# Sums of squares of five norms: pairs of feature tiles added by GpSimd ahead of TensorE

## The diff under test

In all five norms GpSimd adds the square of tile k + 4 to that of tile k, in place, for k = 0 to 3, and TensorE sums the four results, one per quarter of the bank, with no second matmul on top. Each addition starts when square k + 4 has been counted; each matmul waits for its addition. `norm_total` and ScalarE's part stay.

```diff
             def norm_quarters(n):
 
-                for k in range(KD):
-                    g = QUARTER * (k % 4)
-                    pe.wait_ge(S("sq"), sq_count(n) + k + 1)
-                    last = mm(PS[g:g + QUARTER, NORM_BANK[n], :], ones[:, 0:QUARTER], A[:, k, :], start=k < 4, stop=k >= 4)
+                for k in range(KD // 2):
+                    g = QUARTER * k
+                    pe.wait_ge(S("sq_two"), KD // 2 * GROUPED.index(n) + k + 1)
+                    last = mm(PS[g:g + QUARTER, NORM_BANK[n], :], ones[:, 0:QUARTER], A[:, k, :], start=True, stop=True)
                 last.then_inc(S("sq_used"), 1)
...
+            def squares_added(n):
+
+                for k in range(KD // 2):
+                    pool.wait_ge(S("sq"), sq_count(n) + KD // 2 + k + 1)
+                    nc.gpsimd.tensor_tensor(A[:, k, :], A[:, k, :], A[:, KD // 2 + k, :], ALU.add).then_inc(S("sq_two"), 1)
+
+            squares_added(2)
+            squares_added(3)
             for c in range(NT):
                 cols = slice(c * P, (c + 1) * P)
                 pool.wait_ge(S("d_eg"), c + 1)
...
                 nc.gpsimd.tensor_tensor(A[:, 20 + j, :], A[:, 20 + j, :], late_scale, ALU.mult).then_inc(S("wg"), 1)
+            for n in GROUPED[2:]:
+                squares_added(n)
```

## The computation

```python
def rmsnorm_2(x, g):
    xf = x.astype(jnp.float32)
    y = xf * lax.rsqrt(jnp.mean(xf * xf, axis=-1, keepdims=True) + EPS)
    return (y * g.astype(jnp.float32)).astype(x.dtype)
```

## Where the time went without the edit

| | us |
|---|---|
| median of 3 runs | 2251.28 (2250.45 to 2252.84) |
| profiled execution, its own time | 2256.58 |
| profiled execution, span | 2254.7 |
| granted TensorE clock, mean | 0.968 |

### Its profile

How to read it: one execution, slowest core, us unless ns; L and a number is a source line. 1 busy time by engine, 2 the same in 40 slices (tenths; PEclk the granted TensorE clock), 3 DMA queues, 4 the chain that set the end, 5 groups by cost and what they waited for, 6 DMA issues and landing times.

```text
span 2254.7 us, 27072 instructions
## 1 busy us (share of the span) xinstructions
PE 2099.3 (93%) x10510; PEld 1511.5 (67%) x10510; DVE 1184.5 (53%) x1763; ACT 771.6 (34%) x1336; POOL 87.1 (4%) x112
## 2 busy tenths in 40 slices
PE   7999999799787877699999999999999899999998
PEld 3888757533232222267786978888887787888887
DVE  4799857420000000268766438778425755877833
ACT  3322453333111111254672532224224654222423
POOL 0000000021100000000031000000000000000000
PEclk9999999899899999799997999999999999999999
DMA  9442214589999999712211123222223102232231
GB/s 400 188 161 100 75 75 187 221 330 425 407 399 428 428 426 426 311 38 75 75 38 39 38 75 112 78 108 102 90 108 122 65 5 108 75 112 95 92 112 75
DMA packets 33645, 384.70 MB, mean 171 GB/s; under 512 B 6896, under 2 KB 7168, under 8 KB 10768
## 3 DMA queue, kind: packets, MB, share of 16 engines
q1 hardware_dynamic: 27952, 374.95, 41.5%
q0 software_dynamic: 5600, 8.45, 1.0%
HBM read 380.75 MB, written 13.16 MB: 175 GB/s over the span
## 4 chain that ended last, share of the span: by engine, by line
PE 75%; DMA 13%; DVE 9%; ACT 2%; issue 1%; SPq 0%; POOL 0%; DVEq 0%; POOLq 0%; ACTq 0%
PE PS L702 19%; PE PS L703 18%; PE PS L704 18%; DMA A<-wexp 8%; PE PS L937 6%; DMA h<-wexp 4%; PE PS L987 3%; PE PS L1150 1%; DVE A L2062 1%; DVE A L2141 1%; PE PS L662 1%; PE PS L1382 1%; PE PS L1048 1%; PE PS L682 1%; DVE sm L2826 0%
## 5 line engine op out<-in xcount | busy, mean ns | idle before, releaser
L703 PE MATMUL PS<-h_r,w_hi_r 128*128 128x512 f32 (+1 forms) x1096 | 422.3, 385 | 0.0
L702 PE MATMUL PS<-h_hi_r,w_hi_r 128*128 128x512 f32 (+1 forms) x1032 | 410.0, 397 | 2.2 <-DVE h_r L2512 1.0
L704 PE MATMUL PS<-h_hi_r,ring_r 128*128 128x512 f32 (+1 forms) x1032 | 400.9, 388 | 0.0
L1690 ACT ACTIVATE w_hi_r<-ring 128x1024 fp32r<-128x1024 f32 x192 | 201.7, 1058 | 533.0 <-PE PS L704 317.4
L2493 DVE TENSOR_TENSOR ring_r<-ring,w_hi_r 128x1024 fp32r<-128x1024 f32 x192 | 233.9, 1222 | 284.0 <-ACT w_hi_r L1690 283.9
L703 PEld LDWEIGHTS PS<-h_r,w_hi_r 128*128 128x128 f32 x1096 | 206.6, 188 | 44.8 <-issue 4.5
L702 PEld LDWEIGHTS PS<-h_hi_r,w_hi_r 128*128 128x128 f32 x1032 | 194.3, 188 | 51.2 <-issue 7.7
L937 PE MATMUL PS<-A 128*64 128x512 f32 x768 | 185.2, 639 | 43.1 <-DMA A<-wexp 41.0
L704 PEld LDWEIGHTS PS<-h_hi_r,ring_r 128*128 128x128 f32 x1032 | 194.3, 188 | 40.0
L2486 DVE TENSOR_TENSOR A<-A,PS 128x512 f32<-128x512 f32 x12 | 8.2, 687 | 359.3 <-PE PS L937 359.3
L937 PEld LDWEIGHTS PS<-A 128*64 128x64 f32 x768 | 60.4, 147 | 164.0 <-issue 147.2
(11 more groups left out here) (511 smaller groups left out, 3267.3 us busy)
## 6 DMA issues: line engine op xcount, KB each, us to landing
A<-wexp SPq DMA_DIRECT2D x64, 2048.0 KB, 19.7
ring<-wall SPq DMA_DIRECT2D x63, 2048.0 KB, 7.8
ring<-wexp SPq DMA_DIRECT2D x16, 2048.0 KB, 25.1
h<-wexp SPq DMA_DIRECT2D x16, 2048.0 KB
A<-wada SPq DMA_DIRECT2D x12, 2048.0 KB, 14.9
x<-xt_in SPq DMA_DIRECT2D x2, 2048.0 KB, 10.4
A<-y_assignments SPq DMA_DIRECT2D x4, 1024.0 KB, 7.9
h_tokens<-A SPq DMA_DIRECT2D x4, 512.0 KB, 3.0
```

The costliest lines, as they stand in the source:

```text
L702: mm(out, w[0], x_[0], start=first, stop=False)
L703: mm(out, w[0], x_[1], start=False, stop=False)
L704: return mm(out, w[1], x_[0], start=False, stop=last_)
L1690: a_(w_hi_r[:, :, j * P:(j + 1) * P], ring[:, slot, :, j * P:(j + 1) * P], ACT.Copy).then_inc(S("w_hi"), 1)
```

## On the chip

Change in run time: +0.63%.

| | before | after |
|---|---|---|
| median of 4 runs, us | 2252.06 (2250.45 to 2253.23) | 2266.35 (2264.89 to 2268.58) |
| ratio after / before | | 1.0063, 95% interval 1.0051 to 1.0074 |
| profiled execution, span, us | 2254.7 | 2263.7 |

The kernel became slower by 14.3 us (2266.35 - 2252.06; the interval says 11.5 to 16.7). In the profiled executions the spans differ by 9.0 us only. The work ahead of the first norm, which the change does not touch, happened to be 4.0 us shorter in the one of after (first square at 964.49 in place of 968.50), and another 1.1 us less stood in the stretches around the norms, 1.0 of it in the products between the first square and TensorE's arrival at the first norm. So what follows counts inside each norm, from its first square to ScalarE's copy of the sums.

The account below looks back on a forecast made before the run. The prediction took in-order TensorE to bound the kernel around each norm. Its terms, +10.5 us (last three norms), +1.4 (second) and -1.0 (first), summed to +10.9 us: 2262 us, range 2257 to 2267.

Parts of the forecast that it names:

- The products move with the last addition, 3.5 us in each of the last three norms: Last three norms: four GpSimd additions end 3.5 us behind the old last square, delaying TensorE's products; 10.5 us lost in all.
- In the second norm the last addition ends 8.3 us behind the first square, and 1.4 us are lost: Second norm, squares from 984.74: last addition at 993.1, products go on about 994.1 instead of 992.65, losing 1.4 us.
- In the first norm the additions fit ahead of TensorE, and 0.96 us are saved: First norm, at 976.77: squares end long before TensorE comes, so additions fit ahead and halving the matmuls saves 0.96 us.
- The work behind gives none of it back: Behind the norms: the work is TensorE's own, so none of the lost time is recovered.
- The way to the other side: All norms: GpSimd overlaps additions at 0.52 us each, norms save matmuls or break even, about 2250 us; no separate chance given.

## Looking back

### Why the prediction came out as it did

The change had GpSimd add eight squares in pairs so that TensorE sums four tiles in each of five norms. The main cause of its 14.3 us is the one forecast: in each of the last three norms (ahead of the first feed-forward layer, of the attention's projections and of the second feed-forward layer) TensorE, which runs in order, stands and waits for GpSimd's four additions. They begin only behind the fifth square and take 4.93 us, so the last ends 3.45 us behind the last square: 10.4 of the 14.1 us that the norms lost. The four matmuls saved bring nothing there: in the kernel before TensorE went at the pace of the squares (in the norm ahead of the first feed-forward layer its 16 records took 3.82 us, in the first two norms, with all squares ready, 1.92), and the copy came 1.15 us behind the last square, as it now comes 1.18 to 1.71 behind the last addition. With the additions in these three norms alone the kernel took 2262.5 us against 2252.6; with VectorE in GpSimd's place (2.50 us for the four) 2255.1; with GpSimd again, but the squares in the order of the pairs, so that its additions began 1.56 us earlier, 2257.2.

**Direction and size.** 2262 us were forecast, 2257 to 2267; measured 2266.35. The forecast is 4.4 us short, and the result lies near the upper end of the range. Of the 4.4, 3.4 are the loss itself (+10.9 forecast, +14.3 measured); most of the rest is the kernel before, whose median was 2251.28 then and 2252.06 with one more run.

**The products move with the last addition, 3.5 us in each of the last three norms.** Right in mechanism and size for the additions: 3.45 us. The step took GpSimd's time from its multiplication of the same size, 1260 ns; in the changed kernel the additions had 1252 to 1288 where VectorE was quiet. The Trainium skill, GPSIMD Engine Reference, section 3.1, has GpSimd's two-input add 1.96 times as long as VectorE's at 2048 elements; here, at 512, it was 1266 against 685 ns, 1.85 times, so the traces come near to it.

**What was left out: the clock.** A TensorE that waits had been counted as losing its waiting time alone. In the changed kernel the granted clock fell right behind these waits, while the first matmuls of the norm ran, from 1.00 to 0.50, that is from 2.4 to 1.2 GHz. TensorE's windows of the changed kernel in the fifth norm (stretch, its length, TensorE busy, instructions, granted clock, share and GB/s of the DMA engines):

```profile
1890.00:1893.00 3.00, 0.75 (x4) 1.00 0.65 279
1893.00:1895.00 2.00, 1.50 (x3) 0.93 0.00 0
1895.00:1896.00 1.00, 1.00 (x3) 0.50 0.00 0
1896.00:1897.00 1.00, 1.00 (x4) 0.50 0.00 0
1897.00:1898.50 1.50, 1.50 (x3) 0.62 0.00 0
1898.50:1900.00 1.50, 1.50 (x7) 1.00 0.00 0
```

The clock was still low when the last matmuls ran, and the copy followed the last addition by 1.71 us. In the kernel before, at full clock, it followed the last square by 1.15. In the third and fourth norm the clock fell too (0.50 from 1335 to 1338 and from 1704 to 1707) but came back about when the last addition ended: 1.30 and 1.18 us. That is 0.15 + 0.03 + 0.56 = 0.7 us of the result. With the squares in the order of the pairs the clock stayed at 1.00 in the fifth norm, and the copy followed by 1.14 us. So the longest ways to the copy stand where the clock was still low; no run changed the clock and nothing else. Before the change the same stretch of the third norm (1331 to 1339) had 1.00 throughout, and TensorE was busy in every microsecond of it.

**In the second norm the last addition ends 8.3 us behind the first square, and 1.4 us are lost.** This is the term that was mis-sized most: 3.37 us were lost. The step priced the additions at 1.26 us, as if GpSimd were alone, though VectorE works in this stretch; in fact the last one ended 10.2 us behind the first square. The four took 1.73, 1.72, 1.28 and 2.25 us, 6.86 together and 1.9 more than the 4.93 of the late norms. The single instructions show the waiting: the fourth addition, in the changed kernel's timeline of GpSimd and VectorE, against VectorE's subtraction.

```profile
987.37 2.25 POOL L2976 TENSOR_TENSOR A<-A 128x512 f32<-128x512 f32 x1
...
986.69 1.81 DVE L2493 TENSOR_TENSOR ring_r<-ring,w_hi_r 128x1024 fp32r<-128x1024 f32 x1 [1.64 <-ACT w_hi_r L1690]
```

The subtraction ends at 988.50, 1.13 us into the addition, and the addition is 0.98 us longer than one alone; the subtraction itself began beside the third addition and is 0.58 us longer than the 1.23 it has alone. That fits two instructions of which one waits for the other. The Trainium skill, SBUF — State Buffer, section "Who interferes with whom", says that a VectorE instruction with two inputs from SBUF, the on-chip memory, contends with a GpSimd instruction that reads SBUF, and calls the ports that the two share an exclusive lock; both rows are of that kind, and the trace agrees. That VectorE's presence is the cause was read from the trace, in the changed kernel and again with the additions in the first two norms alone (6.86 us both times), and was not tested by taking VectorE's work away.

**In the first norm the additions fit ahead of TensorE, and 0.96 us are saved.** Half right. In the changed kernel TensorE came at 971.78 and the additions ended at 972.27, so TensorE waited and 0.36 us were saved. With the additions in the first two norms alone TensorE came at 974.57, the additions had ended at 974.14, and 0.86 us were saved. Counted from the first square, the additions ended after 7.8 us in both; TensorE came after 7.3 us in the one and 8.2 in the other, and after 8.3 in the kernel before. So the term is a close race, which two executions settled differently.

**The work behind gives none of it back.** Right: from the copy in the third norm to the first square of the fourth both traces have 359.89 us, and the other stretches between the last four norms differ by less than 0.5 us.

**The way to the other side,** that GpSimd's additions overlap and keep up with the squares, did not come: four took 4.93 us, (4.93 - 1.27) / 3 = 1.22 us from one start to the next, while the squares came every 0.52. Nor would it have won there: with GpSimd keeping pace, its last addition would still begin behind the last square, and by the 1.27 us of one addition each of the last three norms would lose about 1.2 us (an estimate; no run had it).

The sum of the misses: 2.0 us in the second norm, 0.6 in the first, and 0.6 in the last three (0.7 of clock, the additions a little shorter than priced), 3.2 us in all, which is what lies between the forecast 10.9 and the 14.1 in the norms.

### What to carry to other kernels

A reduction that feeds an engine running in order should be priced by when its last input is ready, not by how many of that engine's instructions it saves: here four matmuls, 0.9 us at most, were bought with 3.45 us of waiting. They are worth their 0.9 us only where TensorE comes after the inputs are ready, as in the first norm. Where it waits for the producer, an addition between the two puts its own length on the path: even VectorE, whose four additions took 2.50 us, lost 0.96 us per norm at full clock. The loss is smaller with a faster adder (2.4 us less per norm) and with a producer that writes the pairs early (1.5 us less). And a price for GpSimd taken from a row where VectorE was quiet holds only where VectorE is quiet.

### What the runs showed of the hardware that was not expected

- Waiting of TensorE can cost beyond itself: the granted clock fell from 1.00 to 0.50 in all three late norms of the changed kernel, and where it was still low at the end the copy came 1.71 us behind the last addition, in place of 1.15 behind the last square. With VectorE adding, it fell in one norm of three, in the middle of a wait of 2.6 us, and was low until behind 1703; that norm took 0.9 us more to the copy (2.00 against 1.13) and 1.0 us more behind it (7.52 against 6.53).
- Beside GpSimd's additions one VectorE instruction of 128x512 with two inputs from SBUF took 1783 ns where the kernel before had 747 to 752, so the loss goes both ways.
